# Unread products put into four waits of TensorE, in a two-layer decoder step with mixture-of-experts layers

## The chip, the cores and the metric

The kernel runs on one core of one Trainium2 chip. The metric is device time in microseconds (us), and smaller is better. Before the change the median of three runs is 1094.91 us (1091.19 to 1095.37). Engines are named as in the profile: PE is TensorE, PEld its weight loads, DVE VectorE, ACT ScalarE, POOL GpSimd, SP SyncE.

## The reference

One inference step of a two-layer trunk for 512 prompt tokens and 8 sample tokens of width 1024, all in float32. Layer 0 mixes by dilated attention and a convolution, layer 1 by a causal pooling mixer; after each mixer and after each expert layer stands a residual sum with a layer norm. Both layers then run the same mixture of 16 experts, of which each token takes two:

```
logits = tok @ router_w;  scores = softmax(logits);  sel = scores + router_bias
group  = argmax over 4 groups of (sum of the group's two largest sel)
eidx   = the two largest sel inside that group
gate   = scores[eidx] / sum(scores[eidx])
a = tok @ w1[e];  b = tok @ w3[e]                    # 1024 -> 256, each expert e
y = (silu(a) * b * combine[e]) @ w2[e]               # 256 -> 1024, summed over experts
h = layer_norm(4**0.25 * h + y)
```

Layer 1's mixer takes, per channel group, the mean of the last 2, 4, 8 or 16 rows minus the row itself, a 256x256 product and a scale.

## The kernel before

Stages follow each other, with a barrier of all engines between them: projection and attention, merging and convolution, `project_out` (layer 0's sum, norm and routing), `experts` of layer 0, which also holds the pooling mixer, the norms between the layers and layer 1's routing (`PoolMixer`), and `experts` of layer 1 with the last sum and norm (`Finish`). Within a stage each engine has its own program, written out in the order in which it runs, and the engines meet at semaphores. PE's instructions therefore run in the order of the code, and a wait holds up all that stands behind it on PE.

**Routing** (`Router`). PE turns each tile of rows around (`turn`, L1171) and forms the logits (L1189). DVE then picks the experts in a chain of some forty small operations and signals `chosen`. PE forms ranks by three products with constants (`pe_tables`, L1198 to L1200), DVE makes one-hot slots from them and signals `slots`, and PE makes the slot table (L1205) and a second form of it (L1211), both with 16-bit operands.

**Experts** (`experts`). A pass takes up to 128 rows of one expert. POOL gathers the rows by indirect DMA (`got`), after ACT has cleared the buffer (L1693). PE turns the rows (`turn_x`, L1599), ACT and DVE copy them out, PE multiplies by w1 and w3 (`up`, L1605, or L1610 for passes of 64 rows), turns the gated result (L1615) and multiplies by w2 (`down`, L1622 or L1627). There are 17 passes in each layer. Weights of four experts fit on the chip; the first two are there before the stage starts, and SP loads each further expert (L1568 to L1570, 3 x 1024 KB) when the pass that used its place four experts earlier is done (`y_done`). In the third pass's turn DVE stops for a planning step (`plan.extras`), and PE then waits for the gated rows (L1615).

**Between the layers** (`PoolMixer.tensor`). When all results are written, SP loads them, and DVE adds them and takes the norm of one tile after another. PE turns each tile (`turn_h`, L1975), multiplies by the pooling weights (`project`, L1984) and by the band of the means (`mix`, L1997 to L2001). DVE takes up each tile's `mix` in a fixed order among its norms (`VECTOR`).

A matmul on float32 shows as two records in the trace, so that `up` of one pass, written as 8 matmuls, is x16. `banks` are the eight result banks of 512 float32 columns; `cst` is the table of constants with the 128x128 identity in it.

Of the kernel before, what the change touches and what calls it, by code (L numbers as in the profile page):

```python
# [144 lines left out]

def bank(k, i, n=1):
    return k.ps[:, i * 512:(i + n) * 512]


def cst(k, name, rows=P):  # L150
    a, n = WHERE[name]
    return k.cst[0:rows, a:a + n]
# [3 lines left out]
def project_and_attend(k, st):  # L156
# [152 lines left out]
    def _(pe):  # L309
        ident = cst(k, "ident")  # L310
        pe.wait_ge(k.cst_in, 64)
        for cc in range(2):
            last = pe.transpose(bank(k, 4)[:, cc * 40:cc * 40 + CW + 3], vecs[0:CW + 3, cc * P:(cc + 1) * P],
                                ident[0:CW + 3, 0:CW + 3])
        last.then_inc(vecs_turned, 1)
        for t in range(NT):
            R = rows_of(t)
            pe.wait_ge(x_in[t], 16)
            if t >= 2:
                pe.wait_ge(xT_ready, t - 1)  # L320
            for kk in range(KT):
                b = 2 * (t % 2) + kk // 4
                last = pe.transpose(bank(k, b)[:, (kk % 4) * P:(kk % 4) * P + R],
                                    xs[0:R, t, kk * P:(kk + 1) * P], ident[0:R, 0:R])
            last.then_inc(x_turned, 1)
        pe.wait_ge(xT_ready, NT)

        def project(u):
            c, t = units[u]
            if t == 0:  # L330
                n = c + 1
                pe.wait_ge(w_in[n % 2], 32 * (n // 2 + 1) - (16 if n % 2 == 0 else 0))
            if u == 0:
                pe.wait_ge(conv_taken, 4)
            if u >= 2:
                pe.wait_ge(proj_taken, taken_before(u - 1))
                if units[u - 2][1] == PT:
                    pe.wait_ge(s_kept, units[u - 2][0] + 1)
            for kk in range(KT):
                if t < PT:  # L340
                    last = pe.matmul(bank(k, u % 2), tile_cols(kk, c // 3, t), W[:, (c + 1) % 2, kk],  # L341
                                     start=kk == 0, stop=kk == KT - 1)
                else:
                    j = 32 * (kk % 4)
                    last = pe.matmul(bank(k, u % 2)[j:j + 32], xTs[:, kk], W[:, (c + 1) % 2, kk],
                                     start=kk < 4, stop=kk >= 4)
            last.then_inc(proj_done, 1)
# [788 lines left out]
class Router:  # L1136
# [56 lines left out]
    def pe_tables(self, pe):  # L1193
        k = self.k

        pe.wait_ge(self.chosen, 1)
        flat = lambda x: x[:].rearrange("p t e -> p (t e)")
        pe.matmul(bank(k, 6)[:, 0:NT * NE], cst(k, "before"), flat(self.A), start=True, stop=False)  # L1198
        pe.matmul(bank(k, 6)[:, 0:NT * NE], cst(k, "ones"), flat(self.C), start=False, stop=True)
        pe.matmul(bank(k, 6)[:, NT * NE:(NT + 1) * NE], cst(k, "ones"), self.tot[:], start=True, stop=True  # L1200
                  ).then_inc(self.ranked, 1)

        pe.wait_ge(self.slots, 1)
        for n in range(2 * NT):
            last = pe.matmul(bank(k, 7)[:, 256:256 + 5 * NE], self.SL[:, n], self.valr[:, n].rearrange("p r e -> p (r e)"),  # L1205
                             start=n == 0, stop=n == 2 * NT - 1)
        last.then_inc(self.tabled, 1)

        for half in range(2):
            for n in range(2 * NT):  # L1210
                pe.matmul(bank(k, 6)[HALF * half:HALF * half + HALF, 128:128 + 2 * NE], self.SL[:, n, 0:HALF],  # L1211
                          self.valr[:, n, 0:2].rearrange("p r e -> p (r e)"), start=n == 0, stop=n == 2 * NT - 1)
# [305 lines left out]
def experts(k, st, l, following):  # L1518
# [22 lines left out]
    fixed = k.fixed[l]  # L1541
    passes = passes_of(fixed)
    last_of = {w: j for j, (w, _, _) in enumerate(passes)}
    XS = NPASS % NW
    plan = Plan(k, st, l)
# [3 lines left out]
    def extra_passes(engine, body):  # L1549

        engine.wait_ge(further_ready, 1)
        n = engine.value_load(k.extras[l][0:1, MAX_EXTRA:MAX_EXTRA + 1], min_val=0, max_val=MAX_EXTRA)
        with engine.If(n > 0):
            with engine.Fori(0, n) as j:
                body(j)
# [36 lines left out]
    @block.tensor  # L1592
    def _(pe):
        ident = cst(k, "ident")

        def turn_x(slot, R):
            for kk in range(KT):
                b, o = kk // 4, kk % 4 * R
                last = pe.transpose(bank(k, b)[:, o:o + R], XG[0:R, slot, kk * P:(kk + 1) * P], ident[0:R, 0:R])  # L1599
            return last  # L1600

        def up(slot, b, R):
            for kk in range(KT):
                if R == P:
                    last = pe.matmul(bank(k, 2 + b), XT[:, kk], w13(slot)[:, kk], start=kk == 0, stop=kk == KT - 1)  # L1605
                    continue
                both = w13(slot)[:, kk].rearrange("p (a f) -> p a f", a=2)
                for half in range(2):
                    out = bank(k, 2 + b)[HALF * half:HALF * half + HALF, 0:2 * P].rearrange("p (a f) -> p a f", a=2)
                    last = pe.matmul(out, XT[:, kk, 0:HALF], both[:, :, P * half:P * half + P], start=kk == 0, stop=kk == KT - 1)  # L1610
            return last

        def turn_g(R):
            for f in range(2 if R == P else 1):
                last = pe.transpose(bank(k, 4)[:, f * P:(f + 1) * P], G[:, f * P:(f + 1) * P], ident)  # L1615
            return last

        def down(slot, R):
            if R == P:
                for hh in range(2):  # L1620
                    for f in range(2):
                        last = pe.matmul(bank(k, 5 + hh), GT[:, f * P:(f + 1) * P], w2(slot)[:, f, 512 * hh:512 * hh + 512],  # L1622
                                         start=f == 0, stop=f == 1)
                return last
            for f in range(2):
                for half in range(2):
                    last = pe.matmul(bank(k, 5)[HALF * half:HALF * half + HALF], GT[:, f * HALF:(f + 1) * HALF],  # L1627
                                     w2(slot)[:, f, 512 * half:512 * half + 512], start=f == 0, stop=f == 1)
            return last

        pe.wait_ge(got[0], 16)
        turn_x(0, P).then_inc(x_turned, 1)
        for j, (w, R, _) in enumerate(passes):
            pe.wait_ge(x_kept, 2 * (j + 1))
            pe.wait_ge(w_in[w % NW], 48 * (w // NW + 1))
            if j >= 2:
                pe.wait_ge(g_ready, j - 1)
            up(w % NW, j % 2, R).then_inc(h_done, 1)
            if j + 1 < NPASS:
                pe.wait_ge(got[(j + 1) % NW], 16 * ((j + 1) // NW + 1))  # L1640
                turn_x((j + 1) % NW, passes[j + 1][1]).then_inc(x_turned, 1)
            if j >= 1:
                pe.wait_ge(gT_kept, j)
                if j >= 2:
                    pe.wait_ge(y_kept, 2 * (j - 1))
                down(passes[j - 1][0] % NW, passes[j - 1][1]).then_inc(y_done, 1)
            pe.wait_ge(g_ready, j + 1)
            turn_g(R).then_inc(g_turned, 1)
        pe.wait_ge(gT_kept, NPASS)
        pe.wait_ge(y_kept, 2 * (NPASS - 1))  # L1650
        down(passes[-1][0] % NW, passes[-1][1]).then_inc(y_done, 1)

        def body(j):
            pe.wait_ge(e_got, 16 * j + 16)
            turn_x(XS, P).then_inc(e_x_turned, 1)
            pe.wait_ge(e_x_kept, 2 * j + 2)
            pe.wait_ge(e_w, 48 * j + 48)
            up(0, 0, P).then_inc(e_h, 1)
            pe.wait_ge(e_g, j + 1)
            turn_g(P).then_inc(e_g_turned, 1)  # L1660
            pe.wait_ge(e_gT, j + 1)
            down(0, P).then_inc(e_y, 1)
        extra_passes(pe, body)
        after.tensor(pe)
# [233 lines left out]
class PoolMixer:  # L1898
# [68 lines left out]
    def tensor(self, pe):  # L1967
        k, route = self.k, self.route
# [39 lines left out]
        def logits(t):  # L2008
            route.logits(pe, t, self.MIXES.index(t))

        pe.wait_ge(self.results_in, 1)
        pe.wait_ge(self.band_in, 16)
        pe.wait_ge(k.pool_in, 64)
# [304 lines left out]
```

## Time and profile before

| | |
|---|---|
| median of three runs | 1094.91 us |
| profiled execution, own time | 1090.34 us |
| its span, first to last instruction | 1088.6 us |
| PE busy | 928.0 us (85%) |
| DVE busy | 437.9 us (40%) |
| mean granted TensorE clock | 0.901 |

The span is followed by 1.7 us of the execution's own time. Granted clock is the share of TensorE's full clock: 1.00 is 2.4 GHz, 0.50 is 1.2 GHz, and the trace has no third level. Times inside the span are counted from its first instruction. Layer 0's routing lies at about 546 to 586 us, its experts at 587 to 768, the work between the layers at 768 to 850, layer 1's routing at 850 to 870, its experts at 870 to 1052.

### The profile page before, as it was taken

To read this page: it belongs to the slowest core of one execution; us is meant where nothing else is said; L and a number is where in the kernel's file an instruction comes from. 1 tells how busy PE (TensorE), PEld (TensorE's weight loads), DVE (VectorE), ACT (ScalarE), POOL (GpSimd) and SP (SyncE) were. 2 spreads that over 40 slices of the span, in tenths; PEclk is the share of its full clock that TensorE was granted. 3 is DMA by queue.
4 is the path that set the end of the run, shared out by engine and by line. 5 is a ranking of instruction groups with operands and counts; after the bars stand their busy time and mean duration, and the time that the engine had idled before them with its cause. 6 is when DMAs were issued, how large, how long until landed. Compare 5 with 4: busy or idle time off the path is not lost. (4 is left out here: it accounts for less than half of the span.)

```text
span 1088.6 us, 10611 instructions
## 1 busy us (share of the span) xinstructions
PE 928.0 (85%) x3720; PEld 525.2 (48%) x3720; DVE 437.9 (40%) x1019; ACT 189.7 (17%) x473; POOL 225.1 (21%) x277
## 2 busy tenths in 40 slices
PE   5999999999999962889973999999299379999976
PEld 4744456666766631333162445454188234444432
DVE  0032343433421239875776141111697524211117
ACT  2100113222231142100012112211032121111110
POOL 0033212421213102233321012121122011122111
PEclk9999999999999976589965999999798579999998
DMA  7123239559459109253371869999618078799934
GB/s 282 60 85 145 86 137 319 184 187 343 166 167 337 52 15 338 81 160 121 125 264 49 317 215 376 365 356 365 233 40 311 2 271 274 251 372 368 363 129 183
DMA packets 117387, 231.17 MB, mean 212 GB/s; under 512 B 11440, under 2 KB 78568, under 8 KB 116678
## 3 DMA queue, kind: packets, MB, share of 16 engines
q1 hardware_dynamic: 107126, 208.46, 55.2%
q0 software_dynamic: 10208, 22.02, 5.6%
q8 instruction: 30, 0.49, 0.2%
q14 instruction: 23, 0.19, 0.0%
HBM read 217.13 MB, written 64.02 MB: 258 GB/s over the span
## 5 line engine op out<-in xcount | busy, mean ns | idle before, releaser
L341 PE MATMUL banks<-expert_w_a,xT 128*128 128x512 f32 x576 | 259.0, 604 | 1.2 <-ACT glu_gate L511 1.2
L341 PEld LDWEIGHTS banks<-expert_w_a,xT 128*128 128x128 f32 x576 | 152.7, 270 | 89.1 <-issue 46.5
L554 DVE TENSOR_TENSOR qk_rows<-banks,b_in_chunk 128x512 f32<-128x512 f32 x24 | 16.6, 692 | 190.5 <-PE banks L341 98.0
L1805 POOL DMA_INDIRECT results<-moe_results,result_rows x34 | 34.6, 1018 | 278.8 <-DVE moe_results L1741 175.9
L1729 DVE TENSOR_TENSOR moe_gated<-moe_silu,banks 128x256 f32<-128x256 f32 (+1 forms) x34 | 12.5, 366 | 191.4 <-ACT moe_silu L1680 151.2
L1605 PE MATMUL banks<-expert_w_a,moe_rowsT 128*128 128x512 f32 x160 | 74.4, 620 | 7.2 <-issue 5.1
L1605 PE MATMUL banks<-expert_w_b,moe_rowsT 128*128 128x512 f32 x160 | 74.1, 618 | 3.2 <-issue 2.7
L642 POOL TENSOR_TENSOR rope_parts<-qk_rows,constants 128x128 f32<-128x128 f32 x24 | 17.3, 721 | 205.8 <-DVE qk_rows L554 205.8
L484 ACT ACTIVATE probs<-scores,neg_max 128x128 f32<-128x128 f32 (+1 forms) x96 | 39.8, 415 | 96.0 <-DVE neg_max L572 96.0
L1605 PEld LDWEIGHTS banks<-expert_w_a,moe_rowsT 128*128 128x128 f32 x160 | 30.9, 199 | 46.7 <-issue 43.3
L1799 POOL DMA_INDIRECT moe_rows<-rows,token_rows x36 | 36.3, 1009 | 73.8 <-ACT moe_rows L1693 59.6
L1605 PEld LDWEIGHTS banks<-expert_w_b,moe_rowsT 128*128 128x128 f32 x160 | 30.8, 198 | 40.9 <-issue 39.9
L842 PE MATMUL banks<-expert_w_a,mixT 128*128 128x512 f32 x96 | 46.6, 648 | 0.4 <-ACT mixT L900 0.4
L1599 PE MATMUL banks<-constants,moe_rows 128*128 128x128 f32 (+1 forms) x272 | 33.2, 266 | 15.2 <-DMA moe_rows<-rows,token_rows 15.2
L597 DVE SCALAR_TENSOR_TENSOR convT<-gluT,conv_taps,convT 128x512 f32<-128x512 f32 x60 | 44.7, 785 | 0.1
L1599 PEld LDWEIGHTS banks<-constants,moe_rows 128*128 128x128 f32 (+1 forms) x272 | 27.1, 144 | 33.8 <-issue 18.4
L829 PE MATMUL banks<-exp_sumsT,constants 8*128 8x512 f32 x24 | 21.9, 1082 | 19.1 <-DVE exp_sumsT L947 19.1
L554 DVE TENSOR_TENSOR expert_w_a<-banks,b_in_chunk 128x512 f32<-128x512 f32 x12 | 8.3, 691 | 70.0 <-PE banks L341 70.0
L1622 PE MATMUL banks<-expert_w_a,moe_gatedT 128*128 128x512 f32 x80 | 36.4, 598 | 0.0
L1622 PE MATMUL banks<-expert_w_b,moe_gatedT 128*128 128x512 f32 x80 | 36.2, 596 | 0.0
L1741 DVE COPY moe_results<-banks 128x512 f32<-128x512 f32 x20 | 13.8, 690 | 51.4 <-PE banks L1622 51.4
L1690 ACT COPY moe_results<-banks 128x512 f32<-128x512 f32 x34 | 19.9, 585 | 82.6 <-PE banks L1622 59.6
(340 smaller groups left out, 1330.5 us busy)
## 6 DMA issues: line engine op xcount, KB each, us to landing
expert_w_a<-in_moe_w SPq DMA_DIRECT2D x48, 1024.0 KB, 11.7
expert_w_b<-in_moe_w SPq DMA_DIRECT2D x48, 1024.0 KB, 11.3
expert_w_a<-in_w_in SPq DMA_DIRECT2D x10, 2048.0 KB, 8.6
out_s_attn<-in_cache_attn_w SPq DMA_DIRECT2D x8, 2044.0 KB, 18.4
expert_w_a<-in_cache_attn_w SPq DMA_DIRECT2D x32, 256.0 KB
expert_w_b<-results SPq DMA_DIRECT2D x12, 512.0 KB, 5.3
q_broadcast<-sample_q SPq DMA_DIRECT2D x8, 512.0 KB
rows<-h SPq DMA_DIRECT2D x8, 512.0 KB
```

Of the source, the lines that this page charges most:

```text
L341: last = pe.matmul(bank(k, u % 2), tile_cols(kk, c // 3, t), W[:, (c + 1) % 2, kk], start=kk == 0, stop=kk == KT - 1)
L484: last = act.activation(PR[:, i % 2, cols], S[:, i % 2, cols], ACT.Exp, bias=k.nm[:, g, t, h:h + 1], scale=SCALE, accum_out=k.sums[:, g, t ...
L554: dve.tensor_tensor(dst, bank(k, u % 2), bias[:, c % 2], ALU.add).then_inc(proj_taken, 1)
L597: last = dve.scalar_tensor_tensor(out=dst, in0=src, scalar=k.taps[:, cc, w:w + 1], in1=dst, op0=ALU.mult, op1=ALU.add)
L829: pe.matmul(bank(k, g), cst(k, "sel", NH)[:, j * P:(j + 1) * P], lT[:, g], start=True, stop=True).then_inc(f_spread, 1)
L842: last = pe.matmul(bank(k, 3 + 2 * (t % 2) + hh), k.mixT[:, kk, t * P:(t + 1) * P], k.wo[kk // 4][:, kk % 4, 512 * hh:512 * hh + 512], sta ...
L1599: last = pe.transpose(bank(k, b)[:, o:o + R], XG[0:R, slot, kk * P:(kk + 1) * P], ident[0:R, 0:R])
L1605: last = pe.matmul(bank(k, 2 + b), XT[:, kk], w13(slot)[:, kk], start=kk == 0, stop=kk == KT - 1)
L1622: last = pe.matmul(bank(k, 5 + hh), GT[:, f * P:(f + 1) * P], w2(slot)[:, f, 512 * hh:512 * hh + 512], start=f == 0, stop=f == 1)
L1690: act.copy(*y_part(0, j % NW)).then_inc(y_kept, 1 if passes[j][1] == P else 2)
L1799: pool.indirect_dma_start(out=XG[0:R, slot], out_offset=None, in_=k.h_scr[l], in_offset=bass.IndirectOffsetOnAxis(ap=rows, axis=0), bounds ...
L1805: pool.indirect_dma_start(out=out, out_offset=bass.IndirectOffsetOnAxis(ap=rows, axis=0), in_=Y[:, slot, 0:n], in_offset=None, bounds_chec ...
```

## The change

Four lines call a new helper, `warm`, which issues n matmuls of 128x128 (identity) by 128x512 (constants), float32, into a bank that holds nothing needed any more. Nothing reads the result, and the matmuls have no semaphore of their own.

```
+def warm(k, pe, b, n):
+    for _ in range(n):
+        pe.matmul(bank(k, b), cst(k, "ident"), k.cst[:, 0:512], start=True, stop=True)
...
     def pe_tables(self, pe):                       # in both layers
+        warm(k, pe, 0, 5)
         pe.wait_ge(self.chosen, 1)
...
                   ).then_inc(self.ranked, 1)
+        warm(k, pe, 0, 2)
         pe.wait_ge(self.slots, 1)
...
+        warm(k, pe, 3, 4)                          # experts, in both layers
         pe.wait_ge(got[0], 16)
         turn_x(0, P).then_inc(x_turned, 1)
...
+        warm(k, pe, 7, 16)                         # PoolMixer.tensor, once
         pe.wait_ge(self.results_in, 1)
         pe.wait_ge(self.band_in, 16)
```

That is 38 matmuls (76 records) more on PE; the other engines have the same instructions as before. On PE, at layer 0's routing and first pass, the order before is this (L1189 are the last logits, L1198 to L1211 the tables, L1599 the first gathered rows turned, L1605 their first product):

```order
L1189 MATMUL banks<-route_w,route_hT 8x16 x8
L1198 MATMUL banks<-route_chosen,constants 128x80
L1199 MATMUL banks<-route_earlier,constants 128x80
L1200 MATMUL banks<-route_all_chosen,constants 128x16
L1205 MATMUL banks<-route_token_value_by_part,route_slot_one_hot 128x80 x10
L1211 MATMUL banks<-route_token_value_by_part,route_slot_one_hot 64x32 x20
L2272 UNCONDITIONAL_BRANCH
L1592 UNCONDITIONAL_BRANCH
L1599 MATMUL banks<-constants,moe_rows 128x128 x8
L1605 MATMUL banks<-expert_w_a,moe_rowsT 128x512 x8
```

and with the change, at the same place (L153 are the added products; the other lines are numbered 6 to 10 higher):

```order
L1195 MATMUL banks<-route_w,route_hT 8x16 x8
L153 MATMUL banks<-constants 128x512 x5
L1205 MATMUL banks<-route_chosen,constants 128x80
L1206 MATMUL banks<-route_earlier,constants 128x80
L1207 MATMUL banks<-route_all_chosen,constants 128x16
L153 MATMUL banks<-constants 128x512 x2
L1213 MATMUL banks<-route_token_value_by_part,route_slot_one_hot 128x80 x10
L1219 MATMUL banks<-route_token_value_by_part,route_slot_one_hot 64x32 x20
L2282 UNCONDITIONAL_BRANCH
L1600 UNCONDITIONAL_BRANCH
L153 MATMUL banks<-constants 128x512 x4
L1607 MATMUL banks<-constants,moe_rows 128x128 x8
```

Nothing is moved: five, two and four products now stand ahead of the waits for the choices, the slots and the rows, and layer 1 has the same. On PE, at the passage from layer 0's experts to the first tile of the pooling mixer, the order before is this (L1622 is the last `down`, L1975 the first tile turned, L1984 its projection):

```order
L1622 MATMUL banks<-expert_w_a,moe_gatedT 128x512 x4
L1554 REGISTER_ALU
L1554 COMPARE_AND_BRANCH
L1553 UNCONDITIONAL_BRANCH
L1975 MATMUL banks<-constants,h 128x128 x8
L1984 MATMUL banks<-pool_w,expert_w_b 128x256 x8
```

and with the change:

```order
L1630 MATMUL banks<-expert_w_a,moe_gatedT 128x512 x4
L1562 REGISTER_ALU
L1562 COMPARE_AND_BRANCH
L1561 UNCONDITIONAL_BRANCH
L153 MATMUL banks<-constants 128x512 x16
L1984 MATMUL banks<-constants,h 128x128 x8
L1993 MATMUL banks<-pool_w,expert_w_b 128x256 x8
```

Here sixteen products stand between the last pass and the first tile, ahead of the wait for the results and for the first tile's norm.

## Rows read from the trace of the kernel before

**Rows 1.** The page's slices of the span: granted TensorE clock in tenths.

```profile
PEclk9999999999999976589965999999798579999998
```

**Rows 2.** PE's timeline, layer 0: start, us, engine, line, operation, tiles, count [idle before].

```profile
577.38 0.72 PE L1198 MATMUL banks<-route_chosen,constants 128*128 128x80 f32 x2 [9.86 <-DVE route_all_chosen L1275]
...
583.82 0.85 PE L1205 MATMUL banks<-oute_token_value_by_part,route_slot_one_hot 128*128 128x80 f16 x10 [4.99 <-DVE route_slot_one_hot L1300]
...
592.98 1.97 PE L1599 MATMUL banks<-constants,moe_rows 128*128 128x128 f32 x8 [7.31 <-DMA moe_rows<-rows,token_rows]
595.73 8.85 PE L1605 MATMUL banks<-expert_w_a,moe_rowsT 128*128 128x512 f32 x16 [0.78 <-DVE moe_rowsT L1725]
604.41 1.04 PE L1599 MATMUL banks<-constants,moe_rows 128*128 128x128 f32 x8
```

**Rows 3.** PE's timeline, layer 0, second pass and after the planning step.

```profile
606.23 7.13 PE L1605 MATMUL banks<-expert_w_a,moe_rowsT 128*128 128x512 f32 x16 [0.28 <-DVE moe_rowsT L1725]
...
638.83 0.33 PE L1615 MATMUL banks<-constants,moe_gated 128*128 128x128 f32 x1 [1.52 <-DVE moe_gated L1729]
639.43 8.83 PE L1605 MATMUL banks<-expert_w_b,moe_rowsT 128*128 128x512 f32 x16 [0.27 <-DVE moe_rowsT L1725]
```

**Rows 4.** Stretches of the first pass: busy times (records) by engine, PEclk, DMA, GB/s.

```profile
595.73:599.20 3.47, 3.47 (x4) 1.51 (x5) 0.00 (x0) 1.14 (x1) 1.00 (x1) 0.50 0.90 306
599.20:604.60 5.40, 5.40 (x15) 2.43 (x14) 0.00 (x0) 0.00 (x0) 0.00 (x0) 1.00 1.07 374
```

**Rows 5.** PE's timeline, layer 1, first pass.

```profile
876.44 1.97 PE L1599 MATMUL banks<-constants,moe_rows 128*128 128x128 f32 x8 [7.90 <-DMA moe_rows<-rows,token_rows]
879.19 8.77 PE L1605 MATMUL banks<-expert_w_a,moe_rowsT 128*128 128x512 f32 x16 [0.78 <-DVE moe_rowsT L1725]
```

**Rows 6.** ACT's timeline: first operation of layer 0's expert stage.

```profile
586.77 3.90 ACT L1693 ACTIVATE moe_rows<-constants 128x1024 f32<-128x1024 f32 x4 [18.00 <-PEq L2223]
```

**Rows 7.** PE's timeline near the end: the first sums, products of a scaled identity.

```profile
1056.36 8.89 PE L2181 MATMUL banks<-h,join_alpha 128*128 128x512 f32 x16 [4.77 <-POOLq L1850]
```

**Rows 8.** The stretch before that, columns as in Rows 4.

```profile
1050.00:1056.30 6.30, 1.59 (x8) 0.29 (x4) 0.00 (x0) 0.58 (x1) 1.96 (x2) 1.00 0.17 64
```

**Rows 9.** PE's timeline at the start of the program: transposes only.

```profile
8.43 3.85 PE L323 MATMUL banks<-constants,h 128*128 128x128 f32 x17 [0.79 <-DMA h<-in_x_prompt]
```

**Rows 10.** The same, from 12.1 us.

```profile
11.89 1.15 PE L323 MATMUL banks<-constants,h 128*128 128x128 f32 x8
```

**Rows 11.** DVE's timeline, layer 0's routing.

```profile
578.95 0.24 DVE L1288 TENSOR_TENSOR route_tmp<-route_one_hot,banks 128x80 f32<-128x80 f32 x1 [0.22 <-PE banks L1200]
...
584.71 0.24 DVE L1303 COPY slot_table<-banks 128x80 f32<-128x80 f32 x1 [0.94 <-PE banks L1205]
```

**Rows 12.** PE's timeline between the layers.

```profile
766.37 1.94 PE L1627 MATMUL banks<-expert_w_b,moe_gatedT 128*64 128x512 f32 x8 [0.87 <-DVE moe_gatedT L1732]
786.40 1.94 PE L1975 MATMUL banks<-constants,h 128*128 128x128 f32 x8 [18.09 <-DVE h L1126]
789.11 5.99 PE L1984 MATMUL banks<-pool_w,expert_w_b 128*128 128x256 f32 x16 [0.77 <-ACT expert_w_b L2052]
```

**Rows 13.** Stretches there, columns as in Rows 4.

```profile
768.00:773.20 5.20, 0.31 (x2) 0.00 (x0) 1.72 (x2) 0.59 (x1) 1.30 (x2) 1.00 0.18 69
773.40:786.00 12.60, 0.00 (x0) 0.00 (x0) 10.16 (x12) 0.00 (x0) 1.54 (x1) 0.50 0.83 299
```

**Rows 14.** DVE's timeline between the layers.

```profile
791.61 1.28 DVE L1126 SCALAR_TENSOR_TENSOR h<-h,ffnnorm_stats,expert_w_b 128x1024 f32<-128x1024 f32 x1
...
834.50 1.22 DVE L2109 SCALAR_TENSOR_TENSOR h<-h,banks 128x1024 f32<-128x1024 f32 x1 [3.29 <-PE banks L2001]
```

**Rows 15.** Layer 0's later passes as one stretch, columns as in Rows 4.

```profile
648.00:756.00 108.00, 103.03 (x462) 51.13 (x462) 18.28 (x46) 21.03 (x40) 21.04 (x21) 1.00 1.01 349
```

**Rows 16.** Who PE waited for in layer 0's experts: us in total, times, longest.

```profile
PE banks L1605 <- issue: 3.9, 3, 1.5
```

**Rows 17.** SP's timeline: the load into the first place freed after the planning step.

```profile
650.96 0.37 SPq L1568 DMA_DIRECT2D expert_w_b<-in_moe_w  x1
```

More of the change, by code:

```diff
@@ L147, in bank, with warm @@
     return k.ps[:, i * 512:(i + n) * 512]
+def warm(k, pe, b, n):
+    for _ in range(n):
+        pe.matmul(bank(k, b), cst(k, "ident"), k.cst[:, 0:512], start=True, stop=True)
 def cst(k, name, rows=P):
@@ L1194, in pe_tables @@
         k = self.k
+        warm(k, pe, 0, 5)
         pe.wait_ge(self.chosen, 1)
@@ L1201, in pe_tables @@
                   ).then_inc(self.ranked, 1)
+        warm(k, pe, 0, 2)
         pe.wait_ge(self.slots, 1)
@@ L1629, in down @@
             return last
+        warm(k, pe, 3, 4)
         pe.wait_ge(got[0], 16)
@@ L2009, in logits @@
             route.logits(pe, t, self.MIXES.index(t))
+        warm(k, pe, 7, 16)
         pe.wait_ge(self.results_in, 1)
```

## The prediction

> **What bounds the kernel now.** I read the granted clock first. PE is busy 85% of the span, and in most slices its clock is at 9 tenths or more, but three stretches fall to 5: one ahead of layer 0's routing, which the change does not touch, and one at each layer's routing and first pass [rows 1]. Then I read PE's timeline there. In layer 0 PE waits 9.86 us for the choices, 4.99 us for the slots and 7.31 us for the first gathered rows [rows 2]. When the rows come, the eight transposes take 1.97 us and the first product 8.85 us; the same work a little later takes 1.04 and 7.13 us [rows 2, 3]. The stretches say why: the product begins at a clock of 0.50 (1.2 GHz), four records in 3.47 us, and from 599.2 us runs at 1.00 (2.4 GHz) [rows 4]. Layer 1 repeats it with 1.97 and 8.77 us [rows 5]. These lie on the path: nothing but PE works on the first pass once its rows are there, and all later passes follow from it.
>
> Third, what bounds the later passes. From 648 to 756 us PE is busy 103.0 of 108 us, and the DMA share is 1.01 [rows 15]; PE's remaining waits are for weights, three of at most 1.5 us [rows 16]. Weights and PE are level there. But this stream is tied to PE's early passes: its first load is issued at 650.96 us, when the pass after the planning step gives a place free [rows 17]. So I expect time saved in the first pass to move the whole stream.
>
> Fourth, between the layers: PE stands 18.09 us idle, and the clock, still 1.00 up to 773.2 us, is 0.50 from 773.4 on [rows 12, 13].
>
> **The price of an added product.** Four matmuls are eight records. A record of this shape takes 7.13/16 = 0.45 us at full clock [rows 3] and 3.47/4 = 0.87 us at half clock [rows 4]. The bounds for each place, full and half clock:
> five (10 records) 4.5 to 8.7 us in a wait of 9.86; two (4 records) 1.8 to 3.5 us in 4.99; four (8 records) 3.6 to 6.9 us in 592.98 - 586.77 = 6.21 us, counted from the first operation of the stage [rows 6]; sixteen (32 records) 14.3 to 27.7 us in 18.09. So the first two always fit. The four end between 2.6 us before the rows and 0.7 us after them. The sixteen fit at full clock, at which they begin.
>
> Do such products raise the clock? The nearest row is the sum with a scaled identity at the end: same shape, same kind of operand, 8.89 us for 16 records [rows 7], where full clock throughout would be 7.13. It lost 1.76 us, about four records, and then ran at full clock. I take the same for the four: 3.6 + 1.76 = 5.3 us, end at about 592.1, so 0.9 us before the rows, with the clock up.
>
> Does it stay up until the rows are turned and copied? From both sides: before that last sum PE had idled 4.77 us and the clock was still 1.00 [rows 7, 8], and between the layers it lasted 4.9 us past the last product, from 768.3 to 773.2 [rows 12, 13]. Against it, after the planning step a wait of 1.52 us and the turn after it were enough: the next product took 8.83 us [rows 3]. A pause of 1 us, transposes, then 0.78 us is nearer to what survived. I take "stays up".
>
> A rule of the Trainium skill speaks against this. At the start of the program 17 transposes took 3.85 us, 0.23 each, and the eight after them 1.15 us, 0.14 each, with nothing else on PE [rows 9, 10]: transposes alone were followed by the faster step. The Trainium skill, TensorE: Matmul & The Clock Gate, Part 4: PE-mode transpose, says that transposes do not count as PE activity for the clock as matmuls do. By that rule the pause would run from the last added product to the first `up`, some 3.6 us, and the clock might fall in it; this case's trace does not agree with the rule. It is a rival below.
>
> **The sum, against the profiled execution's 1090.34 us.**
> First pass, layer 0: transposes 1.97 - 1.04 = 0.93, product 8.85 - 7.13 = 1.72 [rows 2, 3]: 2.65 us. Layer 1: 0.93 + 8.77 - 7.13 = 2.57 us [rows 5]. Together 5.2. Bounds: if the products end late and the clock is low, -0.7 in each layer; if the clock of another run had risen later than here, more than 5.2, since all 16 records at half clock would take 13.9 us.
> Choices: DVE waits only 0.22 us for the ranks [rows 11], so at most that in each layer. Slots: DVE waits 0.94 us, of which PE's records are 0.85 [rows 2, 11]; at full clock half of these, 0.4. But both waits leave idle time behind the added products (at least 1.2 and 1.5 us, at most 5.4 and 3.2), and a clock that is half when they begin may not be up when they end. Between 0 and 0.6 us in each layer; I take 0.25, 0.5 in all.
> Between the layers: the sixteen begin at 768.3 us and at 0.45 end at 782.6, leaving 3.8 us to the first tile at 786.40. If the clock held, the transposes would save 0.9 us and the projection would end before tile 1's norm, at 791.61 + 1.28 = 792.89 [rows 14]; PE gets to tile 1 at 789.11 + 5.99 = 795.10 now, so at most 2.2 us are gained there, less what DVE's order takes back. DVE's one long wait for PE in this stretch is 3.29 us [rows 14], so up to 2.2 could reach the end. But 3.8 us is much nearer to the 4.9 us after which the clock was gone, and well over the 1.52 us that were enough once. I take 0.3.
> Sum: 5.2 + 0.5 + 0.3 = 6.0 us. On the profiled execution that is 1084.3; but it was a low one, 4.6 us under the median, and the three runs alone spread over 4.2 us. Median less sum is 1088.9. I predict 1088, near the second, for the median is what will be measured. 0.5% is 5.5 us, about what a measurement of this kernel can tell from no change, so "faster" means under 1089.4.
>
> What is late next: the second product of each layer (L1605 at 606.23) needs only rows and weights that are there already, and the planning step moves along with it, since it begins when DVE has copied the third pass.
>
> **Rivals.**
> *The clock falls again before the rows' product.* For it: the 1.52 us case. Against it: what survived 4.8 us, and the transposes at the start [rows 3, 7 to 10]. Then the first pass stays as it is, and 0.8 us of the smaller terms remain: 1094. Chance 0.17. The Trainium skill's rule on transposes, named above, would lead to the same place.
> *The stream of weights takes it back.* DMA share 1.01 from 648 on [rows 15], so a PE that comes earlier would only wait longer. Against it: the stream's start hangs on PE [rows 17], and PE, too, is 95% busy. Then 1094.5. Chance 0.08.
> *The clock holds between the layers as well.* Then 2 us more than the sum come off there, and 1.7 us where a pass after the planning step no longer runs low [rows 3]: 1088.9 - 3.7, so about 1085. Chance 0.08.
> *The sixteen overrun.* Their clock is half when they begin, and stays so: 27.7 us instead of 18.09, so the first tile comes 9.6 us late. PE then runs at full clock and wins back at most 0.9 + 2.2 us, and the four are 0.7 us late twice: 9.6 - 3.1 + 1.4, about 8 us slower, 1103. It decides from 18.09/0.87 = 21 records at half clock on. Against it: the clock is 1.00 at 768 us [rows 13], and the sum near the end shows such products raising it [rows 7]. Chance 0.05.
>
> **How the numbers follow.** The forecast has 0.62, with its own range of 1084 to 1091, since the moments at which the clock rises and falls need not be those of this trace; four fifths of that, 0.50, lie under 1089.4. With the rival of the clock that holds, faster is 0.58. Slower is 0.05. Same is the rest: 0.12 of the forecast, 0.17 and 0.08, so 0.37. The range 1083 to 1095 takes in the forecast, the clock that holds, and most of the two that end near 1094.
>
> **What would show it.** Right: in both layers the first product (`up`) near 7.1 us and the transposes before it near 1.0 at clock 1.00; the last added product of the four ending before the rows arrive; the load now at 650.96 some 2.7 us earlier, relative to the routing's end. DVE's 0.94 us for the slot table hardly shorter. Between the layers the first projection still near 6 us. Wrong: a first product near 8.8 us with the clock falling between the added products and it; or a first product at 7.1 us and yet longer waits of PE for weights; or the first tile's transposes beginning when the added products end instead of with the norm.

## The result, and the profile after

The changed kernel takes 1081.41 us (median of 6 runs, 1080.10 to 1087.39) against 1093.02 us for the kernel before (6 runs, 1091.19 to 1095.37): a ratio of 0.9903, with a 95% interval of 0.9876 to 0.9931. That is faster by the 0.5% that the prediction had set as its mark, and so as forecast, but 6.6 us below the predicted 1088 and 1.6 us below the range. The profiled execution took 1080.74 us with a span of 1079.0, against 1090.34 and 1088.6 before.

PE's timeline of layer 0 in the changed kernel answers to [rows 2, 3]. L153 are the added products; the columns are start, us, engine, line, operation, tiles, count and the idle time before.

```profile
561.44 4.12 PE L1195 MATMUL banks<-route_w,route_hT 128*128 128x16 f32 x32
565.49 6.52 PE L153 MATMUL banks<-constants 128*128 128x512 f32 x10
575.44 0.45 PE L1205 MATMUL banks<-route_chosen,constants 128*128 128x80 f32 x2 [3.43 <-DVE route_all_chosen L1283]
...
576.13 3.61 PE L153 MATMUL banks<-constants 128*128 128x512 f32 x4
581.70 0.53 PE L1213 MATMUL banks<-oute_token_value_by_part,route_slot_one_hot 128*128 128x80 f16 x10 [1.96 <-DVE route_slot_one_hot L1308]
...
584.38 6.44 PE L153 MATMUL banks<-constants 128*128 128x512 f32 x8 [1.51 <-PEq L2233]
590.65 1.08 PE L1607 MATMUL banks<-constants,moe_rows 128*128 128x128 f32 x8
592.52 7.13 PE L1613 MATMUL banks<-expert_w_a,moe_rowsT 128*128 128x512 f32 x16 [0.78 <-DVE moe_rowsT L1734]
```

The four take 6.44 us for eight records, where full clock would give 3.6: they begin at half clock, and they end as the rows come. The transposes start right behind them, and they and the first product run as fast as a later pass: 1.08 and 7.13 us. The stretches show the clock (busy time and records of PE, PEld, DVE, ACT, POOL, then the granted clock, DMA share and GB/s); they answer to [rows 4].

```profile
590.00:592.50 2.50, 1.74 (x10) 0.85 (x8) 0.93 (x3) 0.71 (x2) 1.16 (x2) 1.00 0.15 48
592.52:599.40 6.88, 6.88 (x16) 3.09 (x17) 0.00 (x0) 1.14 (x1) 1.77 (x2) 1.00 0.86 257
```

Layer 1's first pass, against [rows 5]:

```profile
864.02 6.57 PE L153 MATMUL banks<-constants 128*128 128x512 f32 x8 [1.46 <-PEq L2233]
870.42 1.04 PE L1607 MATMUL banks<-constants,moe_rows 128*128 128x128 f32 x8
872.24 7.13 PE L1613 MATMUL banks<-expert_w_a,moe_rowsT 128*128 128x512 f32 x16 [0.78 <-DVE moe_rowsT L1734]
```

What I had left out of the sum stands a little later. After the planning step the product took 8.83 us in layer 0 [rows 3], and before the change the same in layer 1:

```profile
922.19 0.33 PE L1615 MATMUL banks<-constants,moe_gated 128*128 128x128 f32 x1 [1.50 <-DVE moe_gated L1729]
922.79 8.83 PE L1605 MATMUL banks<-expert_w_b,moe_rowsT 128*128 128x512 f32 x16 [0.27 <-DVE moe_rowsT L1725]
```

With the change the same pauses are followed by 7.13 us in both layers:

```profile
633.92 0.33 PE L1623 MATMUL banks<-constants,moe_gated 128*128 128x128 f32 x1 [1.52 <-DVE moe_gated L1738]
634.52 7.13 PE L1613 MATMUL banks<-expert_w_b,moe_rowsT 128*128 128x512 f32 x16 [0.27 <-DVE moe_rowsT L1734]
...
914.22 7.13 PE L1613 MATMUL banks<-expert_w_b,moe_rowsT 128*128 128x512 f32 x16 [0.27 <-DVE moe_rowsT L1734]
```

Between the layers nothing came, against [rows 12, 13]. The sixteen end 4.58 us ahead of the first tile, the clock is still 1.00 up to 780.4 us and 0.50 from 781.2 on, and the projection takes 5.97 us where it took 5.99.

```profile
762.26 14.00 PE L153 MATMUL banks<-constants 128*128 128x512 f32 x32
780.85 1.71 PE L1984 MATMUL banks<-constants,h 128*128 128x128 f32 x8 [4.58 <-DVE h L1132]
783.32 5.97 PE L1993 MATMUL banks<-pool_w,expert_w_b 128*128 128x256 f32 x16 [0.77 <-ACT expert_w_b L2062]
```

```profile
767.10:780.40 13.30, 9.16 (x22) 3.79 (x20) 10.29 (x12) 0.00 (x0) 1.54 (x1) 1.00 0.79 281
781.20:786.80 5.60, 4.83 (x15) 3.81 (x14) 5.46 (x8) 1.07 (x2) 1.52 (x1) 0.50 0.44 169
```

The rest of the path is in three rows: DVE's wait for the slot table (0.94 us in [rows 11]; 0.63 in layer 0 now, though still 0.94 in layer 1), PE's waits for weights in layer 0's experts (3.9 in three in [rows 16]), and the load that the planning step's pass sets free (at 650.96 us in [rows 17]).

```profile
582.27 0.24 DVE L1311 COPY slot_table<-banks 128x80 f32<-128x80 f32 x1 [0.63 <-PE banks L1213]
```

```profile
PE banks L1613 <- issue: 4.7, 3, 1.9
```

```profile
644.34 0.37 SPq L1576 DMA_DIRECT2D expert_w_b<-in_moe_w  x1
```

The load is issued 6.62 us earlier, and PE's waits for weights grew by 0.8 us (4.7 against 3.9): the stream did move with PE, and gave back 0.8 us. I then cut both traces at the same instructions and took the differences, before less after. "Ranks" is the start of the first product on the choices (L1198, now L1205), "second" the start of the second product on gathered rows, "planning" the start of the product after the planning step.

| stretch | layer 0 | layer 1 |
|---|---|---|
| start of the span to the ranks (layer 1: last pass of layer 0 to the ranks) | 577.38 - 575.44 = 1.94 | 98.49 - 98.67 = -0.18 |
| ranks to second | 28.85 - 25.86 = 2.99 | 29.37 - 26.57 = 2.80 |
| second to planning | 33.20 - 33.21 = -0.01 | 33.18 - 33.18 = 0 |
| planning to the next product | 11.64 - 9.94 = 1.70 | 11.64 - 9.95 = 1.69 |
| next product to the last | 110.68 - 111.32 = -0.64 | 110.61 - 110.70 = -0.09 |
| last product to the end | | 43.51 - 44.09 = -0.58 |

They add up to 9.6 us. From the ranks to the second product it is 5.8, which the forecast had; 3.4 come from the products after the planning step; 1.9 lie ahead of anything the change touches; 1.5 are given back, 0.6 of them at the end, where the last sums happened to take 9.45 us in place of 8.89.

The 1.9 are luck. The last product of layer 0's mixer ended at 546.32 us before and at 544.22 here; over all 18 profiles of this document, whose code up to there is the same, it ended anywhere between 543.2 and 550.7.

### The profile page after: what moved, and what is told of

Same layout as the page of the kernel before. It is cut to its first block and busy times, and to the rows that moved or that the text cites. A ratio compares the mean times of both kernels' runs of the same rounds, so it can differ in the third digit from the quotient of the medians.

```text
span 1079.0 us, 10763 instructions
## 1 busy us (share of the span) xinstructions
PE 961.2 (89%) x3796; PEld 537.0 (50%) x3796; DVE 439.1 (41%) x1019; ACT 189.9 (18%) x473; POOL 224.7 (21%) x277
## 5 line engine op out<-in xcount | busy, mean ns | idle before, releaser
L1613 PE MATMUL banks<-expert_w_a,moe_rowsT 128*128 128x512 f32 x160 | 71.0, 597 | 8.0 <-issue 5.9
L1613 PE MATMUL banks<-expert_w_b,moe_rowsT 128*128 128x512 f32 x160 | 70.7, 594 | 3.2 <-issue 2.7
L153 PE MATMUL banks<-constants 128*128 128x512 f32 x76 | 46.9, 779 | 3.0 <-PEq L2233 3.0
```

Of the source, the lines that this page charges most:

```text
L153: pe.matmul(bank(k, b), cst(k, "ident"), k.cst[:, 0:512], start=True, stop=True)
```

## The experiments

The theory: the gain is the clock of the first pass over the gathered rows, bought by the four products ahead of it. Rivals: the products in the other three waits, or simply handing PE work. The kernel before ran beside each; its median was 1091.2 to 1092.3 us.

**The four alone, and the other places alone.** The edits take lines of the change away; the fourth kernel adds a product that the change does not have:

```
e1_four_only:    - warm(k, pe, 0, 5)   - warm(k, pe, 0, 2)   - warm(k, pe, 7, 16)
e2_tables_only:  - warm(k, pe, 3, 4)   - warm(k, pe, 7, 16)
e3_sixteen_only: - warm(k, pe, 0, 5)   - warm(k, pe, 0, 2)   - warm(k, pe, 3, 4)
e4_plan_only:    none of the four lines; before the wait for g_ready in experts:
+            if j == 3:
+                warm(k, pe, 7, 1)
```

> Of the added products only the four ahead of the first gathered rows are kept, in both layers. Theory A (the gain is the first pass at full clock, plus the products after the planning step, which run at full or half clock by chance from one execution to the next): the first product takes about 7.1 us in both layers, where before had 8.85 and 8.77; some 6 to 7 us faster than before in the median, that is 1086 to 1087 against 1093. Rival B (the places act together, each holding the clock for the next): the four alone give less than half of the 11.6 us, under 5.

> Only the five and the two in the routing are kept, in both layers. Theory A: DVE's wait for the slot table falls from 0.94 us to between 0.6 and 0.94, the first product stays near 8.8 us; 0.5 to 1 us faster than before. Rival B: with the tables' clock up, the first pass gains too and the time falls by 3 us or more.

> Only the sixteen between the layers are kept. Theory A: the first tile's transposes start at full clock, the first projection still takes near 6 us, DVE's order takes the rest back: 0 to 0.5 us faster. Rival B: the end of the stretch between the layers comes 2 us earlier or more.

> None of the change; instead one unread product stands in PE's wait of 1.5 us after the planning step, in both layers. Theory A (the fall of the clock there is a matter of chance in each execution, half of them or so): the product after the step takes 7.1 us in every execution, 1.7 us less per layer where it was slow, so 1.5 to 3.4 us faster in the median. Rival B (before loses 1.7 us there in every execution): 3.4 us faster in the median. Rival C (it costs nothing as a rule): no change.

Measured: the four alone 1081.23 us, ratio 0.9917 (0.9887 to 0.9946); the choices' and tables' products 1089.40, 0.9988 (0.9966 to 1.0010); the sixteen 1092.89, 1.0010 (0.9991 to 1.0030); the product in the planning step 1089.31, 0.9985 (0.9963 to 1.0007). The four carry the gain; none of the others can be told from no change. The four alone gave 9 to 10 us, more than the 6 to 7 that theory A had for them, so its size was missed on the same side as the prediction's. With the choices' and tables' products alone the first product is even longer than in the profile before:

```profile
589.40 1.97 PE L1607 MATMUL banks<-constants,moe_rows 128*128 128x128 f32 x8 [7.27 <-DMA moe_rows<-rows,token_rows]
592.16 9.62 PE L1613 MATMUL banks<-expert_w_a,moe_rowsT 128*128 128x512 f32 x16 [0.78 <-DVE moe_rowsT L1733]
```

The four alone do not always spare the product after the planning step. In this profile it is at half clock for a part in layer 0, and 7.13 us in layer 1:

```profile
635.57 0.33 PE L1621 MATMUL banks<-constants,moe_gated 128*128 128x128 f32 x1 [1.52 <-DVE moe_gated L1736]
636.17 8.83 PE L1611 MATMUL banks<-expert_w_b,moe_rowsT 128*128 128x512 f32 x16 [0.27 <-DVE moe_rowsT L1732]
```

**Clock or mere issuing; more and fewer places.**

```
e5_narrow:     in warm: - pe.matmul(bank(k, b), cst(k, "ident"), k.cst[:, 0:512], ...)
                        + pe.matmul(bank(k, b)[:, 0:16], cst(k, "ident"), k.cst[:, 0:16], ...)
e6_after_plan: the change, and the product in the planning step as in e4
e7_more_places: e6, and
  layer 0, behind the logits of tiles 0, 1 and 2 of five:  + warm(k, pe, 2, 2)
  layer 1, ahead of logits(PT):  + four products of 128 columns, bank 7
           ahead of logits(2) and of logits(3):  + warm(k, pe, 2, 2)
e8_four_tables: the change, - warm(k, pe, 7, 16)
```

> All four places as in the changed kernel, in the same order and with the same waits, but each added product is 16 columns wide in place of 512, so TensorE is handed as many instructions and is busy for a small part of the time. Theory (the gain is the clock of the first pass over the gathered rows): the waits stay almost empty, the granted clock is 0.50 when the transposes start, the first product takes 8.8 us or more in each layer, and the time is that of the kernel before, 1088 to 1094 us. Rival (what helps is that instructions are in TensorE's queue or that its sequencer is awake, not the clock): the first products take about 7.2 us and the time is 1080 to 1084 us, as with the full columns.

> The changed kernel with one more unread product of 512 columns (bank 7) in the planning step's wait, in both layers. Theory (the product after the planning step is at half clock in some executions only, 8.83 us against 7.13): both products after the planning step take 7.13 us, and the time is between that of the changed kernel and 2 us below it, 1078.5 to 1081.5 us. Rival (the extra product holds up the products behind it or the planning's reads): 1082 to 1085 us.

> As the run with the product in the planning step, and further unread products among the last logits: two in layer 0 behind the logits of each tile but the last, and in layer 1 four of 128 columns before the last turn and two of 512 behind each of turns 2 and 3. In the kernel before, the logits' small chains run at the clock's half level (about 3.6 us a chain against an estimated 1.85 at full level). Theory (an idle TensorE costs twice: its wait, and then work at half clock): the last chain of logits ends up to 1.8 us earlier in each layer, total 1074 to 1080 us. Rival (the added products stand ahead of the logits and delay the chain that sets the choices): 1082 to 1088 us.

> The changed kernel without the sixteen products between the layers: the four before the gathered rows and those in the choices' and tables' waits stay. Theory (the sixteen bring nothing, since the first projection between the layers took 5.97 us with them and 5.99 without): the time of the changed kernel within 1 us, 1080 to 1083 us. Rival (they keep the clock up further on in layer 1): 1084 to 1087 us.

Measured: e5 1090.65 us, 0.9990 (0.9969 to 1.0011); e6 1081.46, 0.9905 (0.9875 to 0.9935); e7 1080.80, 0.9888 (0.9855 to 0.9922); e8 1083.26, 0.9914 (0.9885 to 0.9944). The narrow products issue as many instructions in the same places and win nothing: the clock is 0.50 when the rows are turned and 0.59 in most of the first product (columns as above).

```profile
592.00:594.90 2.90, 1.97 (x8) 1.57 (x8) 0.69 (x1) 0.69 (x2) 1.95 (x2) 0.50 0.28 55
594.90:600.50 5.60, 5.56 (x8) 2.50 (x9) 0.00 (x0) 1.18 (x1) 0.99 (x1) 0.59 0.93 296
```

That ends the rival of mere issuing. e7's median lies 0.8 us above the 1074 to 1080 that its theory had. e6 and e8 cannot be told from the change itself: the product in the planning step and the sixteen are each worth less than this measurement resolves. e8's median lies above the 1080 to 1083 that I gave it, but its interval overlaps that of the change.

**The kernel before again, the four in one layer at a time, and further products among the logits.**

```
b1_before_again, b2_before_again: the kernel before;  a1_after_again, a2_after_again: the change
e10_first_layer:  only the four:  + if l == 0: warm(k, pe, 3, 4)
e12_second_layer: only the four:  + if l == 1: warm(k, pe, 3, 4)
e9_second_logits: e7 without the products in layer 0's logits
e11_one_each:     e9, and in layer 0 one product behind the logits of tiles 0, 1 and 2
```

> The kernel before, run and profiled once more. Theory (what its first pass over the gathered rows loses at half clock differs from one execution to the next, and the execution that the sum was made from was a mild one): at least one of the two first products takes 9.0 us or more, where that execution had 8.85 and 8.77. Rival (the loss is the same in each execution, and the extra gain has another place): both take 8.7 to 8.9 us. Time 1085 to 1096 us in either case.

> The kernel before with only the four unread products ahead of the gathered rows, and in layer 0 alone. The run with the four in both layers was some 9 us below the kernel before, of which the intervals of the traces show 3.2 us in layer 0 and 3.1 us in layer 1 (from the ranks to the second product). Theory (the layers' gains are alike and add): half of the gain, 1085.5 to 1088.5 us; layer 1's first product as in the kernel before, 8.8 us or more. Rival (one layer carries the gain, or layer 0's shift moves where the clock falls in layer 1): below 1084 or above 1090 us.

> As the run with further products among the logits, without those in layer 0 (layer 1's and the planning step's stay). In that run layer 1's wait from the last pass to the ranks was 95.92 us against 98.3 to 98.8 in the others, and layer 0's products among the logits, 7.6 us of TensorE, gave back what they won. Theory (layer 1's are a gain of 2.5 to 3.3 us, layer 0's none): 1077 to 1080 us. Rival (layer 1's gain is given back by the weights' stream as well): 1081 to 1083 us.

> As the run before it in this list, and in layer 0 one unread product of 512 columns behind the logits of each tile but the last, in place of two. Theory (one product, 0.43 us at full and 0.86 us at half clock, costs less than it wins where it keeps the clock up for the last tile's logits, 4.12 against 2.45 us): 0 to 2 us below that run. Rival (one product is not enough for the clock, and its time stands ahead of the logits): 1 to 3 us above that run.

> The kernel before with only the four unread products ahead of the gathered rows, and in layer 1 alone. Theory (each layer's first pass gives about 3.1 us, and products after the planning step that run at half clock in some executions give the rest): 1087 to 1089 us, as with layer 0 alone. Rival (layer 1 gives what is missing): 1084 to 1086.5 us.

> The kernel before, profiled a third time. Theory: both products after the planning step take 8.83 us, as in the two profiles of it so far, and the first products 8.7 us or more; from the ranks to the second product 28.7 to 29.5 us. Rival (chance alone): at least one of the two takes 7.13 us. Time 1085 to 1096 us.

> The changed kernel, profiled again. Theory (its fast executions are those in which both products after the planning step take 7.13 us, its slow ones those with 8.83 us): first products 7.13 us, and a time under 1082 us with both at 7.13, 1082 to 1084 with one, above that with two. Rival (the executions differ at other places): no such order.

> The changed kernel, profiled a third time: as for the run before it in this list.

Layer 0 alone gives 1088.82 us, 0.9965 (0.9942 to 0.9988); layer 1 alone 1088.30, 0.9983 (0.9960 to 1.0006). Each is about 3 us under the kernel before; the median of layer 1 alone is inside the theory's 1087 to 1089, that of layer 0 0.3 us above its 1085.5 to 1088.5. But 3 and 3 make 6, and both layers together gave 9 to 10. The interval of each of these times reaches some 2.5 us to either side, so the times do not settle it.

The profiles say more when the stages ahead of the routing, which no edit touches, are left out. From the end of layer 0's mixer to the end of the span the three profiles of the kernel before take 542.0, 542.2 and 543.6 us, the four in layer 0 alone 538.7, in layer 1 alone 539.1, and the four in both layers (the change three times, e1 and e8) 534.7 to 538.6, 536.1 in the mean. So the layers give 3.9 and 3.5 us, and both together 6.5: within the scatter of these few profiles they add up.

b1 missed: its first products took 8.83 and 8.61 us, neither the 9.0 of the theory nor quite the 8.7 to 8.9 of the rival of a constant loss. b2 in layer 0 spoke for the theory:

```profile
592.66 1.97 PE L1599 MATMUL banks<-constants,moe_rows 128*128 128x128 f32 x8 [7.47 <-DMA moe_rows<-rows,token_rows]
595.41 9.45 PE L1605 MATMUL banks<-expert_w_a,moe_rowsT 128*128 128x512 f32 x16 [0.78 <-DVE moe_rowsT L1725]
```

Over all profiles, the first product of a layer without full-width products ahead of it took 8.61 to 10.19 us in 16 cases (mean 9.18), and with them 7.13 us in all 20. Taken over three profiles of each kernel, though, the stretch from the ranks to the second product went from 29.08 to 26.15 us in layer 0 and from 29.18 to 26.40 in layer 1: 5.7 us, no more than in the first pair. So the first pass is not where the missing time is.

The product after the planning step is. All three profiles of the kernel before have it at 8.83 us in both layers. With the four ahead of the first pass, and nothing in the planning step, it took 7.13 us in layer 1 in 6 of 6 profiles (without them in 2 of 7), and in layer 0 in 2 of 6 (without them in 1 of 7). With a product in the planning step it took 7.13 us in all 10.

What decides it can be read from what stood ahead. All the work between the first pass and this pause takes the same time in every profile, so a longer first product, or four products that take longer, means a later rise of the clock. Sorted by that, the 26 cases without a product in the planning step fall into groups that do not overlap:

| ahead of the pause | cases | product behind the pause |
|---|---|---|
| without the four, first product 8.61 to 9.45 us | 11 | 8.83 us |
| without the four, first product 9.62 to 10.19 us | 3 | 7.13 us |
| the four in 5.13 to 5.39 us | 3 | 8.83 us |
| the four in 6.30 to 6.57 us | 8 | 7.13 us |
| the four in 6.64 us | 1 | 8.83 us |

So it goes with the moment at which the clock last rose, and the four move that moment ahead of the rows. In layer 1 they took 6.30 to 6.57 us in all six, in layer 0 only in two of six. No run varies the moment alone, so the order is shown and the cause is only argued. Layer 1 with the four in layer 1 alone, and with them in layer 0 alone:

```profile
919.94 0.33 PE L1621 MATMUL banks<-constants,moe_gated 128*128 128x128 f32 x1 [1.50 <-DVE moe_gated L1737]
920.54 7.13 PE L1611 MATMUL banks<-expert_w_b,moe_rowsT 128*128 128x512 f32 x16 [0.27 <-DVE moe_rowsT L1733]
```

```profile
921.69 0.33 PE L1621 MATMUL banks<-constants,moe_gated 128*128 128x128 f32 x1 [1.50 <-DVE moe_gated L1737]
922.29 8.83 PE L1611 MATMUL banks<-expert_w_b,moe_rowsT 128*128 128x512 f32 x16 [0.27 <-DVE moe_rowsT L1733]
```

a1 took 1083.59 us with one such product at 8.83, as its expectation has it. a2 took 1088.17 with one, which it does not: it also lost the clock twice in waits for weights, where the first profile did not.

```profile
695.65 8.80 PE L1613 MATMUL banks<-expert_w_a,moe_rowsT 128*128 128x512 f32 x16 [2.23 <-issue]
...
736.07 8.80 PE L1613 MATMUL banks<-expert_w_a,moe_rowsT 128*128 128x512 f32 x16 [2.65 <-issue]
```

So the executions differ at more places than the planning step, and my theory for a1 and a2 was too narrow.

The logits were the one new gain. In the changed kernel layer 1's last chain runs at half clock:

```profile
837.89 1.95 PE L1177 MATMUL banks<-constants,h 128*128 128x128 f32 x8
841.00 3.60 PE L1195 MATMUL banks<-route_w,moe_rows 128*128 128x16 f32 x16 [1.16 <-ACT moe_rows L1186]
```

and with two products in the pause (e9) at full clock:

```profile
836.55 1.07 PE L1177 MATMUL banks<-constants,h 128*128 128x128 f32 x8
837.46 1.88 PE L153 MATMUL banks<-constants 128*128 128x512 f32 x4
839.18 1.85 PE L1195 MATMUL banks<-route_w,moe_rows 128*128 128x16 f32 x16
```

From layer 0's last pass to layer 1's ranks, e7, e9 and e11 take 95.2 to 95.9 us, where all 15 other profiles take 98.1 to 99.6. From the mixer's end to the end of the span they take 531.1 to 531.5 us, where e6, which has all but these products, takes 534.4. e9 measured 1079.43 us, 0.9891 (0.9865 to 0.9917), and e11 1081.95, 0.9895 (0.9867 to 0.9923). e9 has the lowest median of all, but its interval overlaps that of the change; the 3 us show in the trace, not yet in the time. In layer 0 the products among the logits saved little: from the mixer's end to the ranks e7 takes 30.1 us, e11 31.0, and the other profiles 30.6 to 31.2. e11's median lies 2.5 us above that of e9, where its rival had it, but the intervals of the two overlap.

## Why the prediction was right in kind and wrong in size

**The first pass (5.2) and the tables (0.5): right.** First products of 7.13 us and transposes of 1.0 to 1.1 are what I named as the sign. From the ranks to the second product the forecast had 5.7 us, the first pair shows 5.8 and three pairs show 5.7. Of these the tables gave 0.5 in the mean of the three pairs, by the time from the ranks to the first gather. In the first profile the four ended with the rows and not the 0.9 us ahead of them that I took, since they began at half clock for longer than the sum at the end had [rows 7]; in 8 of the 20 cases they took 5.1 to 5.4 us, as forecast, and ended 0.9 to 1.2 us ahead. They did not delay the rows' transposes by anything that shows: these begin 4.3 to 4.6 us after POOL issues the gather where the four end with the rows, and 4.1 to 4.6 without the four.

That the clock stayed up until the rows' product came true, in 20 of 20 cases, but one of my two reasons for it was misread. The pause of 4.77 us ahead of the last sums did not spare the clock. It was at 1.00 up to 1056.3 us [rows 8], and right behind that, with the first sum just begun, it was at 0.50:

```profile
1056.60:1059.90 3.30, 3.30 (x5) 1.25 (x5) 0.04 (x1) 0.00 (x0) 0.00 (x0) 0.50 0.79 261
```

So the sum's 8.89 us [rows 7] are the same loss as the 8.83 after the planning step, and the row spoke against "stays up" as much as that one did. The outcome was right with less behind it than I thought.

**The step that failed is the product after the planning step.** I had read its 8.83 us in [rows 3] and used it only as evidence against the clock lasting. As a gain it stood in a rival with a chance of 0.08, and there it was tied to the clock holding between the layers, with which it has nothing to do: the latter did not come, the former did. It was worth 3.4 us in the first pair and 2.3 over three pairs (1.70 in layer 1, a third of that in layer 0); by the counts over all profiles (11 of 14 cases at 8.83 us without the four, 4 of 12 with them) it is 1.5. I had assumed that what follows an unchanged pause stays as it was. The runs show that whether the clock falls behind that pause is not a property of the pause alone: the same 1.5 us was followed by 7.13 and by 8.83 us, and which of them goes with the moment at which the clock had last risen. That the first pair shows the full difference in both layers is therefore partly luck. The Trainium skill, TensorE: Matmul & The Clock Gate, Part 1: The HAM clock gate, says that the number of slow matmuls at the start of one and the same kernel varies from run to run; the traces show the like at a restart inside the kernel (8.61 to 9.45 us for the first product in three profiles of the kernel before).

**The base was too high, and that is the largest part of the miss.** 1088 came from the median of three runs, 1094.91. The mean of the 77 later runs of the same kernel is 1091.4, with medians of 1091.2 to 1092.3, and the profiled execution's 1090.34 was the better base of the two. From 1091.4, 6.0 and the 2.3 lead to 1083.1. The kernels with the four in both layers and nothing among the logits (the change, e1, e6 and e8) have medians of 1081.2 to 1083.3 and a mean of 1082.6 over 24 runs. So of the 6.6 us between 1088 and 1081.41, 2.6 are the base (3.5, less the 0.9 that I had taken off the 1088.9), 2.3 the product after the planning step, 1.2 the distance of this median of six runs from the mean of the 24, and 0.5 are left. By the profiles from the mixer's end on, the whole gain is 6.5 us, near the forecast's 6.0; by the means of the times it is 8.8. What makes the two differ is open.

**Between the layers (0.3): right, as far as it can be told.** The pause behind the sixteen was forecast at 3.8 us and was 4.58; the clock fell within the first tile's transposes, and the projection stayed at 6 us. Nothing of the 0.3 shows in the time of the sixteen alone.

**The rivals.** The stream of weights gave back 0.8 us of waits in layer 0, not everything: its first free load came 6.6 us earlier, 3.8 of them counted from the routing's end, where I had named 2.7. The clock did not fall between the last added product and the first pass in any of 20 cases. The sixteen did not overrun: 14.00 us at full clock.

## What to carry to other kernels

Price an idle wait of TensorE twice: its length, and the work behind it that runs at half clock. Unread full-width products in that wait paid here where the work behind them is long, is on the path and comes before the clock falls again (four of them, 5.1 to 6.6 us, ahead of the first gathered rows). Ahead of short work (the tables) or of too long a pause (between the layers) they brought nothing that could be measured, and as many products of 16 columns brought nothing either. Treat every long product whose duration has two values in the trace as a term of its own, and ask of several profiles, not one, how often it takes each.

## What the runs showed of the hardware

- A pause of about 1.5 us on TensorE was followed by 16 records in 7.13 us in some executions and 8.83 us in others of the same kernel, and in 26 cases the two are told apart by the moment at which the clock had last risen. Waits of 2.23 and 2.65 us were followed by 8.80 us, one of 1.92 us by 7.11.
- The fall can come behind the pause: after 4.77 us of pause the clock was still 1.00 [rows 8], and 0.50 a moment into the sum that followed.
- The loss of one such fall was the same in both places: 8.80 to 8.83 us against 7.10 to 7.13, after the planning step and after waits for weights. The first product after the long waits for rows lost a varying amount, 1.5 to 3.1 us.
- Products of 16 columns, as many as of 512 and in the same places, left the clock at 0.50 when the rows were turned.
